# FFN1's weights in a ring of three pieces, and keys over 384 tokens ahead of the SSM input

## The chip, the cores and the metric

The kernel runs on the 8 cores of one Trainium2 chip. Each core gets the whole sequence, rotated so that its own 64 tokens stand first, and all the weights; it writes the output of its own tokens. The cores exchange nothing. The metric is the device time in microseconds (us) of the slowest core. Cores 0 to 3 are one die, 4 to 7 the other.

## The reference, cut to what matters

One layer of a macaron block over T = 16 meta tokens + 512 tokens, width 1024, all in float32:

```
h = h + 0.5 * swiglu(rmsnorm(h), gate, up, down)            # FFN1, width 2816
q, k, v, u, g_s, g_a = split(rmsnorm(h) @ w_in)             # 16 query heads, 4 key heads of 64; u is 512 wide
y_attn = windowed_gqa(q, k, v, sink)                        # |t - s| <= 128, meta keys seen by all
y_ssm  = ssm_branch(u, ...)                                 # S5 scan in both directions, + D*u, GELU, GLU
h = h + (sigmoid(g_s) * (y_ssm @ w_s) + sigmoid(g_a) * (y_attn @ w_a)) @ w_out
h = h + 0.5 * swiglu(rmsnorm(h), gate2, up2, down2)         # FFN2
out = rmsnorm(h)[:, 16:]
```

FFN1, the norm behind it, u, k and v need all tokens (the scan runs over the whole sequence). Everything behind them is needed for a core's own 64 tokens only. Of the keys, the own tokens can see the 64 own ones, 128 to either side and the 16 meta tokens, wherever the rotation has put them.

## The kernel before, in words

**Weights.** All weights come in 100 chunks of up to 1 MB, numbered in the order of use: c = 0 to 37 are FFN1 (per half 11 up-steps, whose chunk holds gate and up weights of 128 columns, and 8 down-steps); 38 and 39 are u (C_U); 40 to 43 the own queries (C_Q); 44 the keys (C_K); 45 the values (C_V); 46 to 53 the gates; 54 the GLU; then the branches, the output and, from 65 on, FFN2. The sync engine's queue (SP) issues their loads strictly in the order of the program. A function slots() gives each chunk a buffer and the chunk that must be done with it (BEFORE); weight_chunk waits for that (`chunk_done`) and then issues the load. The ring has SLOTS = 4 pieces; three more buffers (added) open when all state kernels are kept in memory (all_kept), others later, when their space comes free. Chunks of FFN1, u, k and v may only use the ring.

**Full-token steps.** For 528 tokens every weight and input is split in a high and a low part, both fp32r, and three products are summed. ScalarE (ACT, split_hi) writes the high part of a chunk in one of two buffers wh, VectorE (DVE, split_lo) the low part in ring_lo. stand() goes over 8 or 11 pieces of the contraction, 3 products each, in two halves of 264 columns. Chunk c + 1 is split while c runs on TensorE (PE). Each engine works through its own list; a wait holds up all that is behind it.

**From FFN1 to the mixer.** The program of PE is: u from chunk 38 (two banks), with sum_squares(1) between; then spread_rstd(1), which waits for the diagonals that DVE makes (token_diag) from POOL's rstd; then u from chunk 39; the own queries (four chunks, own_chunk(0, k)); keys(0); the queries turned (turn_own); ssm_input(0); keys(1); ssm_input(1); values; ssm_input(2), and so on. DVE has split_lo of chunk 39 ahead of token_var(1) and token_diag(1). u is written to memory (u_regroup) by ACT's queue and read back in another order (U), by ACT for the first half and by POOL for the second; ssm_input needs it. keys(a) computes 528 columns; the scores pick the 384 they need in three pieces (key_pieces). The values of the middle tile come from xk, a copy of the needed tokens that DVE makes.

**Own-token steps.** These stream the weights in plain float32 from their buffers: 64 tokens stand, the weights flow through in 512 columns. A buffer is free when its chunk is done. The scans of the SSM are DVE's: scan(i) for four blocks of channels, with states_ahead(i) between; the softmax follows in DVE's list.

Of the kernel before, what the change touches and what calls it, by code (L numbers as in the profile page):

```python
# [28 lines left out]
P = 128  # L29
# [36 lines left out]
CW = 2048  # L66
LOAD = 32
SLOTS, ADDED, MORE = 4, 3, 6
TILES = HEADS // 2
# [63 lines left out]
def ssm_slots(c):  # L133
# [5 lines left out]

S_ADDED = SLOTS  # L140
S_HI = S_ADDED + ADDED
# [6 lines left out]

OPENED = {S_HI: C_K, S_HI + 1: C_V, S_X: C_V, S_KEYS: C_GLU,
          **{n: C_U - 4 for n in range(S_ADDED, S_HI)}, **{n: C_GATE + 3 for n in range(S_MORE, S_SCAN)},  # L150
# [55 lines left out]
def build(nc, tokens, key_distance, ssm_mask, ffn1_norm, ffn1_w_gate, ffn1_w_up, ffn1_w_down, mix_norm, w_in,  # L206
# [3 lines left out]
    with ExitStack() as ctx:  # L210
# [32 lines left out]
        with ExitStack() as s0:  # L243
            ring = sb("ring", [P, SLOTS, CW], stack=s0)
        ring_lo = sb("ring_lo", [P, SLOTS, CW], F32R)
        with ExitStack() as s0:
# [24 lines left out]
        diag = sb("diag", [P, FULL + 1, P])  # L271
        rk = diag[0:1, 0, :]
        raw_row = diag[:].rearrange("p t n -> p (t n)")
# [66 lines left out]
        with ExitStack() as s2:  # L340
            sb("to_kern", [P, 2 * GB * P], stack=s2)
            xk = [sb(f"xk_{n}", [P, KD, P], F32R, s2) for n in ("hi", "lo")]
        with ExitStack() as s2:
# [51 lines left out]
        ev_ready, tr_mm, gates_ev, gates_sig = sem("ev_ready"), sem("tr_mm"), sem("gates_ev"), sem("gates_sig")  # L395
        (s_mm, biased, negm_ready, exp_done, p_ready, t_mm, pt_act, xk_ready, rk_mm, rk_ready, pv_mm, yas_ready, dist_in) = (
            sem(n) for n in ("s_mm", "biased", "negm_ready", "exp_done", "p_ready", "t_mm", "pt_act", "xk_ready", "rk_mm", "rk_ready",
                             "pv_mm", "yas_ready", "dist_in"))
# [46 lines left out]
        def of_keys(row):  # L445

            blocks = row[..., AHEAD:KEYS - WINDOW].rearrange("p (b n) -> p b n", n=META)
            return row[..., 0:AHEAD], blocks, row[..., KEYS - WINDOW:KEYS]

        def words(c):  # L450
# [44 lines left out]
        def _(sp):  # L495
# [54 lines left out]
            for j in (0, 1):  # L550
                c = C_U + j
                weight_chunk(c, [cols_of(c, 0, 2 * P, win, 0, KD, COL_U + 2 * j * P)])
                if j == 0:
                    for c in range(C_Q, C_Q + ADDED):
                        own_weights(c)
            own_weights(C_Q + ADDED)
            weight_chunk(C_K, [cols_of(C_K, 0, 2 * P, win, 0, KD, COL_K)])
# [256 lines left out]
        def _(pe):  # L814
# [227 lines left out]
            def value_tile(t):  # L1042
                bank, o = value_at(t)
                back = slice(T - WINDOW, T)
                of_hi, of_lo = ((xh[:, :, 0:P], xl[:, :, 0:P]), xk, (xh[:, :, back], xl[:, :, back]))[t]
                for k in range(KD):
# [58 lines left out]
            def scores(t):  # L1105
# [4 lines left out]
                a, rp = t // 4, t % 2  # L1110
                for n in range(3):
                    for b in (0, 1):
                        part = slice(b * DH, (b + 1) * DH)
                        ins = pe.matmul(of_keys(PS[:, score_bank(t + 2 * b), 0:KEYS])[n],
                                        qT[part, a, 2 * rp:2 * rp + 2, :].rearrange("p r n -> p (r n)"),
                                        key_pieces(kT[part, a])[n], start=True, stop=True)
                ins.then_inc(s_mm, 2)
# [22 lines left out]
            def keys(a):  # L1140

                stand(2 * a, C_K, a, KD, xh, xl, every=2).then_inc(chunk_done if a else k_mm, 1)

            pe.wait_ge(xo_ready, 1)
            pe.wait_ge(u_ready, 2)
            for k in range(4):
                own_chunk(0, k)
            chunk_ready(C_K)
            keys(0)
            turn_own(0)  # L1150
            turn_own(1)
            pe.wait_ge(u_ready, KS)
            pe.wait_ge(k_ready, 1)
            ssm_input(0)
            keys(1)
            ssm_input(1)
            chunk_ready(C_V)
            pe.wait_ge(q_ready, 2)
            pe.wait_ge(xk_ready, 1)
            for n, row in enumerate((rk, rstd_b[0:1, T - WINDOW:T])):  # L1160
                ins = pe.matmul(PS[:, 5, 256 + n:257 + n], row, ones[0:1, 0:1], start=True, stop=True)
            ins.then_inc(rk_mm, 1)
# [138 lines left out]
        def _(act):  # L1301
# [166 lines left out]
            regroup_out(2)  # L1468
            split_hi(C_V)
            regroup_out(3)  # L1470
            all_kept(act)
# [100 lines left out]
        def _(ve):  # L1572
# [263 lines left out]
            ve.tensor_copy(rk[:, 0:OWN], rstd_b[0:1, P:AHEAD])  # L1836
            ve.tensor_copy(rk[:, OWN:P].rearrange("p (b n) -> p b n", n=META), key_pieces(rstd_b[0:1])[1]
                           ).then_inc(xk_ready, 1)
# [4 lines left out]
            split_lo(C_V)  # L1843

            def key_half(a):
# [3 lines left out]
                else:  # L1849
                    ve.wait_ge(k_mm, 1)  # L1850
                ve.tensor_tensor(in_halves(kT[:, a]), pair_of(2 * a), in_halves(rstd_b[:]), ALU.mult
                                 ).then_inc(k_ready, 1)

            key_half(0)

            def scan(i):
# [25 lines left out]
            def states_ahead(i):  # L1882

                par = i % 2
                ve.wait_ge(sx_ready, i + 1)
                if i == 0:
                    ve.wait_ge(chunk_done, C_V + 1)
                after(ve, y_mm, i)
# [6 lines left out]
            scan(0)  # L1895
            key_half(1)
            for i in range(1, KS):
# [166 lines left out]
```

## Time and profile before

| | us |
|---|---|
| median of 3 runs | 664.15 (662.13 to 681.18) |
| profiled execution, its own time | 664.04 |
| its span, first to last instruction, core 0 (the slowest) | 662.3 |
| outside the span | 1.7 |
| PE busy | 617.9 (93%) |
| DVE busy | 389.8 (59%) |
| ACT busy | 180.0 (27%) |
| POOL busy | 118.6 (18%) |
| q1, the queue with the weights: bytes, share of the 16 DMA engines | 100.15 MB, 50.4% |

The profile is one execution on the slowest core; times count from the start of the span. The share of an engine is a mean over stages: FFN1 takes about 430 us of the span, the mixer goes to about 585 us, FFN2 is the rest.

### The profile page before, as it was taken

To read this page: it belongs to the slowest core of one execution; us is meant where nothing else is said; L and a number is where in the kernel's file an instruction comes from. 1 tells how busy PE (TensorE), PEld (TensorE's weight loads), DVE (VectorE), ACT (ScalarE), POOL (GpSimd) and SP (SyncE) were. 2 spreads that over 40 slices of the span, in tenths; PEclk is the share of its full clock that TensorE was granted. 3 is DMA by queue.
4 is the path that set the end of the run, shared out by engine and by line. 5 is a ranking of instruction groups with operands and counts; after the bars stand their busy time and mean duration, and the time that the engine had idled before them with its cause. 6 is when DMAs were issued, how large, how long until landed. Compare 5 with 4: busy or idle time off the path is not lost.

```text
span 662.3 us, 13210 instructions; the slowest of 8 cores (655.2 to 662.3 us)
## 1 busy us (share of the span) xinstructions
PE 617.9 (93%) x5781; PEld 543.2 (82%) x5781; DVE 389.8 (59%) x595; ACT 180.0 (27%) x257; POOL 118.6 (18%) x259
## 2 busy tenths in 40 slices
PE   4899999999999999999999899999799796999985
PEld 4899999999999999999999899998596554334532
DVE  3845358775678646884857767535189986132111
ACT  3735232133121223124222143321123225310000
POOL 2378991300020002000000000020063310000000
PEclk9899999999999999999999899999899798999998
DMA  8635253343346624425213123877979999999992
GB/s 223 165 85 125 65 121 72 66 118 118 79 104 164 190 65 116 127 70 168 63 46 121 54 81 88 254 215 215 321 209 320 329 331 328 333 326 330 340 328 90
DMA packets 104793, 115.30 MB, mean 174 GB/s; under 512 B 13184, under 2 KB 85120, under 8 KB 103968
## 3 DMA queue, kind: packets, MB, share of 16 engines
q1 hardware_dynamic: 92560, 100.15, 50.4%
q0 software_dynamic: 3296, 12.60, 6.1%
q10 hardware_dynamic: 8880, 1.71, 1.5%
q8 instruction: 45, 0.74, 0.5%
q14 instruction: 12, 0.10, 0.1%
HBM read 107.60 MB, written 6.85 MB: 173 GB/s over the span
## 4 chain that ended last, share of the span: by engine, by line
PE 72%; issue 12%; DVE 8%; DMA 6%; ACT 1%; ACTq 1%; POOLq 0%; POOL 0%; DVEq 0%; SPq 0%
PE PS L833 61%; PE PS L853 4%; DMA U<-u_regroup 3%; DMA eb<-phase_kept 2%; DVE sin_ L1869 1%; DVE kern L1892 1%; DMA x_nat<-in_tokens 1%; PE PS L908 1%; DMA u_regroup<-scan_tmp 1%; PE PS L843 1%; PE PS L923 1%; PE PS L1077 1%; DVE scan_tmp L1579 1%; ACTq L1459 0%; PE PS L1123 0%
## 5 line engine op out<-in xcount | busy, mean ns | idle before, releaser
L833 PE MATMUL PS<-xh,wh 128*128 128x264 f32 x800 | 165.2, 288 | 2.6 <-DVE ring_lo L1792 1.9
L833 PE MATMUL PS<-xh,ring_lo 128*128 128x264 f32 x800 | 164.2, 287 | 0.0
L833 PE MATMUL PS<-xl,wh 128*128 128x264 f32 x800 | 164.2, 287 | 0.0
L833 PEld LDWEIGHTS PS<-xh,wh 128*128 128x128 f32 x800 | 125.5, 190 | 4.4 <-issue 3.3
L833 PEld LDWEIGHTS PS<-xh,ring_lo 128*128 128x128 f32 x800 | 125.1, 190 | 0.0
L833 PEld LDWEIGHTS PS<-xl,wh 128*128 128x128 f32 x800 | 124.9, 190 | 0.0
L1594 DVE TENSOR_TENSOR ring_lo<-ring,wh 128x2048 fp32r<-128x2048 f32 (+1 forms) x41 | 83.4, 2034 | 29.2 <-ACT wh L1308 29.0
L1308 ACT ACTIVATE wh<-ring 128x2048 fp32r<-128x2048 f32 (+1 forms) x41 | 69.6, 1697 | 54.2 <-PE PS L833 39.8
L833 PE MATMUL PS<-gh,wh 128*128 128x264 f32 x352 | 72.7, 288 | 3.5 <-issue 3.5
L833 PE MATMUL PS<-gl,wh 128*128 128x264 f32 x352 | 72.6, 288 | 0.0
L833 PE MATMUL PS<-gh,ring_lo 128*128 128x264 f32 x352 | 72.1, 286 | 0.0
L833 PEld LDWEIGHTS PS<-gh,wh 128*128 128x128 f32 x352 | 55.2, 191 | 4.3 <-issue 4.3
L833 PEld LDWEIGHTS PS<-gh,ring_lo 128*128 128x128 f32 x352 | 55.4, 191 | 0.0
L833 PEld LDWEIGHTS PS<-gl,wh 128*128 128x128 f32 x352 | 55.0, 190 | 0.0
L1397 ACT ACTIVATE t<-t 128x528 f32<-128x528 f32 x22 | 14.2, 646 | 116.7 <-DVE t L1751 116.7
L1754 DVE TENSOR_TENSOR t<-PS,rstd_b 128x528 f32<-128x528 f32 x22 | 15.5, 704 | 44.1 <-PE PS L833 44.1
L1770 DVE SCALAR_TENSOR_TENSOR hT<-PS,hT 128x528 f32<-128x528 f32 x16 | 11.3, 707 | 30.6 <-PE PS L833 30.1
L1402 ACT ACTIVATE gh<-t 128x528 fp32r<-128x528 f32 x22 | 14.2, 646 | 51.7 <-DVE t L1758 51.7
L1325 ACT ACTIVATE xh<-hT,gains 128x528 fp32r<-128x528 f32 x16 | 11.8, 738 | 54.7 <-DVE hT L1770 46.9
L1760 DVE TENSOR_TENSOR gl<-t,gh 128x528 fp32r<-128x528 f32 x22 | 15.8, 720 | 15.7 <-ACT gh L1402 15.7
L810 POOL TENSOR_TENSOR rstd_o<-var_o,expo 128x1 f32<-128x1 f32 x2 | 1.1, 570 | 122.6 <-DVE var_o L1965 122.6
L864 PEld LDWEIGHTS PS<-fold,x_area 128*64 128x64 f32 x384 | 14.8, 138 | 9.5 <-issue 5.3
(312 smaller groups left out, 808.5 us busy)
## 6 DMA issues: line engine op xcount, KB each, us to landing
ring<-in_ffn_w_gate SPq DMA_DIRECT2D x22, 512.0 KB, 12.4
ring<-in_ffn_w_up SPq DMA_DIRECT2D x22, 512.0 KB
ring<-in_w_in SPq DMA_DIRECT2D x9, 1024.0 KB
ring<-in_ffn_w_down SPq DMA_DIRECT2D x16, 384.0 KB
ring<-in_ffn_w_down SPq DMA_DIRECT2D x16, 320.0 KB
added<-in_w_in SPq DMA_DIRECT2D x4, 1024.0 KB
more<-in_ffn_w_gate SPq DMA_DIRECT2D x4, 1024.0 KB
w_kept<-w POOLq DMA_DIRECT2D x3, 1024.0 KB, 5.2
```

Of the source, the lines that this page charges most:

```text
L833: ins = pe.matmul(PS[:, bank + a, 0:HALF], w[:, cols], xt[:, k, a * HALF:(a + 1) * HALF], start=k == 0 and n == 0, stop=k == nk - 1 and n ...
L843: ins = pe.matmul(PS[half_of(k), bank, :], x(k), raw(c)[:, k * 512:(k + 1) * 512], start=first and k < 2, stop=last and k >= nk - 2)
L853: ins = pe.matmul(PS[half_of(k), bank, o:o + cols.stop - cols.start], x(2 * k0 + k), raw(c)[:, k * width + cols.start:k * width + cols.sto ...
L864: ins = pe.matmul(PS[half_of(h), TR_BANK[b], o:o + OWN], (ev_q if b < B_GATE else ev)[:, b % 2, cols], fold[:], start=True, stop=True)
L1308: act.activation(hi(c)[:, 0:words(c)], raw(c)[:, 0:words(c)], ACT.Copy).then_inc(w_hi, 1)
L1325: act.activation(xh[:, k, :], hT[:, k, :], ACT.Copy, scale=gains[:, n, k:k + 1]).then_inc(norms[n]["xh_ready"], 1)
L1397: act.activation(t1[:, b], t1[:, b], ACT.Silu).then_inc(silu_done, 1)
L1402: act.activation(gh[:, f % FH, :], t2[:, b], ACT.Copy).then_inc(gh_ready, 1)
L1594: ve.tensor_tensor(left(c)[:, 0:words(c)], raw(c)[:, 0:words(c)], as_f32(hi(c)[:, 0:words(c)]), ALU.subtract).then_inc(w_lo, 1)
L1754: ve.tensor_tensor(in_halves(t2[:, b]), pair_of(4 * b + 2), in_halves(rstd_b[:]), ALU.mult).then_inc(up_scaled, 1)
L1760: ve.tensor_tensor(gl[:, f % FH, :], t2[:, b], as_f32(gh[:, f % FH, :]), ALU.subtract).then_inc(gl_ready, 1)
L1770: ve.scalar_tensor_tensor(out=h, in0=pair_of(down_bank(half, m)), scalar=0.5, in1=h, op0=ALU.mult, op1=ALU.add).then_inc(down_added, 1)
```

## The change

SLOTS goes from 4 to 3: FFN1's, u's, k's and v's chunks use three pieces of the ring. The fourth piece is slot 3; it is open from C_U - 5 for own-token weights. SP's order becomes 38, 40, 41, 42, 43, 39, 44, 45 (it was 38, 40, 41, 42, 39, 43, 44, 45). Chunk 39 now waits for chunk 36 (it was 35), chunk 38 for 35 (it was 34), in general a chunk of FFN1 for the third before it and not the fourth. The first own chunk, 40, no longer waits for all_kept.

The tokens whose keys are needed are put together in place: three blocks of 16 and the last 128, in xh by ACT (two copies behind split_hi of chunk 45, ahead of regroup_out(3)), in xl and rstd_b by DVE (behind the last u tile). keys(a) then is one matmul of 384 columns per product, and both are ahead of ssm_input(0). The xk copies and their waits go; key_half(1) moves ahead of scan(0) and writes 384 columns. The scores take one matmul where they took three.

```diff
-SLOTS, ADDED, MORE = 4, 3, 6
+SLOTS, ADDED, MORE = 3, 3, 6
-S_ADDED = SLOTS
+S_ADDED = SLOTS + 1
-OPENED = {S_HI: C_K, S_HI + 1: C_V, S_X: C_V, S_KEYS: C_GLU,
+OPENED = {SLOTS: C_U - 5, S_HI: C_K, S_HI + 1: C_V, S_X: C_V, S_KEYS: C_GLU,
...
+        def blocks_together(row):
+
+            blocks = row[:, :, AHEAD + OWN:AHEAD + BLOCKS * OWN].rearrange("p k (b n) -> p k b n", n=OWN)[:, :, :, 0:META]
+            return row[:, :, AHEAD + META:KEYS - WINDOW].rearrange("p k (b n) -> p k b n", n=META), blocks
+
+        def window_together(row):
+
+            return row[:, :, KEYS - WINDOW:KEYS], row[:, :, T - WINDOW:T]
...
                 if j == 0:
-                    for c in range(C_Q, C_Q + ADDED):
+                    for c in range(C_Q, C_Q + 1 + ADDED):
                         own_weights(c)
-            own_weights(C_Q + ADDED)
...
-                stand(2 * a, C_K, a, KD, xh, xl, every=2).then_inc(chunk_done if a else k_mm, 1)
+                for k in range(KD):
+                    cols = slice((a + 2 * k) * P, (a + 2 * k + 1) * P)
+                    for n, (w, xt) in enumerate(((hi(C_K), xh), (hi(C_K), xl), (left(C_K), xh))):
+                        ins = pe.matmul(PS[:, 2 * a, 0:KEYS], w[:, cols], xt[:, k, 0:KEYS],
+                                        start=k == 0 and n == 0, stop=k == KD - 1 and n == 2)
+                ins.then_inc(chunk_done if a else k_mm, 1)
...
             chunk_ready(C_K)
+            pe.wait_ge(keys_hi, 2)
+            pe.wait_ge(keys_lo, 2)
             keys(0)
             turn_own(0)
             turn_own(1)
+            keys(1)
             pe.wait_ge(u_ready, KS)
             pe.wait_ge(k_ready, 1)
             ssm_input(0)
-            keys(1)
             ssm_input(1)
...
             split_hi(C_V)
+            act.wait_ge(chunk_done, C_U + 2)
+            act.activation(*blocks_together(xh), ACT.Copy).then_inc(keys_hi, 1)
+            act.wait_ge(keys_hi, 1)
+            act.activation(*window_together(xh), ACT.Copy).then_inc(keys_hi, 1)
             regroup_out(3)
...
-            for dst, src in zip(xk, (xh, xl)):
-                ve.tensor_copy(dst[:, :, 0:OWN], src[:, :, P:AHEAD])
-                blocks = src[:, :, AHEAD:AHEAD + BLOCKS * OWN].rearrange("p k (b n) -> p k b n", n=OWN)[:, :, :, 0:META]
-                ve.tensor_copy(dst[:, :, OWN:P].rearrange("p k (b n) -> p k b n", n=META), blocks)
...
+            ve.tensor_copy(*blocks_together(xl))
+            ve.wait_ge(u_ready, KS)
+            ve.tensor_copy(*blocks_together(rstd_b[:].unsqueeze(1))).then_inc(keys_lo, 1)
+            ve.wait_ge(keys_lo, 1)
+            ve.tensor_copy(*window_together(xl))
+            ve.tensor_copy(*window_together(rstd_b[:].unsqueeze(1))).then_inc(keys_lo, 1)
             split_lo(C_V)
...
             key_half(0)
+            key_half(1)
...
             scan(0)
-            key_half(1)
```

## Rows read from the trace of the kernel before

**Rows 1.** The page's 40 slices of 16.56 us: DMA share in tenths.
```profile
DMA  8635253343346624425213123877979999999992
```
**Rows 2.** Span and mean granted TensorE clock, cores 0 and 1.
```profile
core 0: 662.3 us, clock 0.978
core 1: 655.9 us, clock 0.987
```
**Rows 3.** PE's waits from 615 us, core 0: us in total, times, longest.
```profile
PE PS L1265 <- DMA more_in<-in_ffn_w_down: 1.5, 1, 1.5
...
PE PS L1265 <- DMA more<-in_ffn_w_down: 1.0, 1, 1.0
```
**Rows 4.** Windows of core 0: us, each engine's busy us, PEclk, DMA share, GB/s.
```profile
477.80:483.40 5.60, 5.55 (x73) 5.45 (x74) 0.40 (x1) 2.53 (x6) 1.43 (x3) 0.51 0.56 213
...
480.00:490.00 10.00, 10.00 (x132) 9.74 (x131) 6.89 (x8) 2.88 (x7) 7.95 (x12) 0.84 0.55 132
488.00:640.00 152.00, 136.89 (x1684) 79.54 (x1682) 81.32 (x167) 34.73 (x83) 19.12 (x24) 0.97 0.99 328
```
**Rows 5.** PE in order of time, core 0: start, us, instructions [idle before, releaser].
```profile
459.12 3.65 PE L853 MATMUL PS<-added,sums 128*64 128x512 f32 x16
...
466.14 0.51 PE L833 MATMUL PS<-xh,wh 128*128 128x264 f32 x2
...
472.18 1.15 PE L864 MATMUL PS<-fold,q_area 128*64 128x64 f32 x32
477.85 3.79 PE L1077 MATMUL PS<-U,w 128*64 128x66 f32 x64 [4.52 <-DMA U<-u_regroup]
...
649.22 4.34 PE L1265 MATMUL PS<-ring,ggs 128*64 128x512 f32 x16 [0.56 <-DMA ring<-in_ffn_w_down]
```
**Rows 6.** The same view of core 1.
```profile
458.25 1.94 PE L853 MATMUL PS<-added,sums 128*64 128x512 f32 x8
...
472.29 2.04 PE L1077 MATMUL PS<-U,w 128*64 128x66 f32 x64
...
642.86 4.28 PE L1265 MATMUL PS<-ring,ggs 128*64 128x512 f32 x16 [1.89 <-DMA ring<-in_ffn_w_down]
```
**Rows 7.** The same windows view of core 1.
```profile
480.00:490.00 10.00, 10.00 (x132) 9.77 (x131) 9.75 (x19) 2.55 (x6) 1.96 (x5) 1.00 1.02 370
```
**Rows 8.** SP's issues, core 0, in order of time.
```profile
414.31 0.94 SPq L512 DMA_DIRECT2D added<-in_w_in  x2
...
416.30 8.42 SPq L512 DMA_DIRECT2D ring<-in_w_in  x2
```
**Rows 9.** The windows view of core 0, near the end of FFN1.
```profile
416.00:427.00 11.00, 11.00 (x93) 11.00 (x92) 4.95 (x6) 4.47 (x6) 0.00 (x0) 1.00 0.93 271
```
**Rows 10.** ACT, DVE and PE in order of time, core 0, around chunk 39.
```profile
434.97 1.92 ACT L1308 ACTIVATE wh<-ring 128x2048 fp32r<-128x2048 f32 x1 [0.58 <-DMA ring<-in_w_in]
441.95 0.36 DVE L1624 TENSOR_SCALAR diag<-ident,rcol 16x16 f32<-16x16 f32 x1
445.05 1.05 PE L880 MATMUL PS<-diag,ones 128*128 128x128 f32 x8
```
**Rows 11.** ACT's queue, core 0: u written and read back.
```profile
450.67 0.61 ACTq L1452 DMA_DIRECT2D u_regroup<-scan_tmp  x1
457.03 4.57 ACTq L1459 DMA_DIRECT2D U<-u_regroup  x8
```
**Rows 12.** The chain that ended last, core 0: the last read of u.
```profile
460.39 17.33 DMA U<-u_regroup
```
**Rows 13.** DVE, core 0: the second half of the keys.
```profile
492.67 0.71 DVE L1851 TENSOR_TENSOR kT<-PS,rstd_b 128x528 f32<-128x528 f32 x1
```
**Rows 14.** Windows of core 0 in FFN1: behind an up-chunk's issue at 59.36, a down-chunk's at 347.04.
```profile
61.00:67.00 6.00, 6.00 (x52) 6.00 (x51) 3.62 (x3) 2.95 (x3) 5.17 (x11) 1.00 0.69 170
...
352.00:360.00 8.00, 8.00 (x68) 8.00 (x67) 7.93 (x10) 0.00 (x0) 0.14 (x1) 1.00 0.02 5
```
**Rows 15.** The page's DMA issues: KB each, median us to landing.
```profile
ring<-in_ffn_w_gate SPq DMA_DIRECT2D x22, 512.0 KB, 12.4
```

More of the change, by code:

```diff
@@ L243, in build @@
         with ExitStack() as s0:
-            ring = sb("ring", [P, SLOTS, CW], stack=s0)
-        ring_lo = sb("ring_lo", [P, SLOTS, CW], F32R)
+            ring = sb("ring", [P, SLOTS + 1, CW], stack=s0)
+        ring_lo = sb("ring_lo", [P, SLOTS + 1, CW], F32R)
         with ExitStack() as s0:
@@ L271, in build @@
         diag = sb("diag", [P, FULL + 1, P])
-        rk = diag[0:1, 0, :]
         raw_row = diag[:].rearrange("p t n -> p (t n)")
@@ L340, in build @@
         with ExitStack() as s2:
-            sb("to_kern", [P, 2 * GB * P], stack=s2)
-            xk = [sb(f"xk_{n}", [P, KD, P], F32R, s2) for n in ("hi", "lo")]
-        with ExitStack() as s2:
             more_in = sb("more_in", [P, 2, CW], stack=s2)
@@ L395, in build @@
         ev_ready, tr_mm, gates_ev, gates_sig = sem("ev_ready"), sem("tr_mm"), sem("gates_ev"), sem("gates_sig")
-        (s_mm, biased, negm_ready, exp_done, p_ready, t_mm, pt_act, xk_ready, rk_mm, rk_ready, pv_mm, yas_ready, dist_in) = (
-            sem(n) for n in ("s_mm", "biased", "negm_ready", "exp_done", "p_ready", "t_mm", "pt_act", "xk_ready", "rk_mm", "rk_ready",
+        (s_mm, biased, negm_ready, exp_done, p_ready, t_mm, pt_act, keys_hi, keys_lo, rk_mm, rk_ready, pv_mm, yas_ready, dist_in) = (
+            sem(n) for n in ("s_mm", "biased", "negm_ready", "exp_done", "p_ready", "t_mm", "pt_act", "keys_hi", "keys_lo", "rk_mm", "rk_ready",
                              "pv_mm", "yas_ready", "dist_in"))
@@ L1043, in value_tile @@
                 bank, o = value_at(t)
-                back = slice(T - WINDOW, T)
-                of_hi, of_lo = ((xh[:, :, 0:P], xl[:, :, 0:P]), xk, (xh[:, :, back], xl[:, :, back]))[t]
+                of_hi, of_lo = xh[:, :, tile(t)], xl[:, :, tile(t)]
                 for k in range(KD):
@@ L1110, in scores @@
                 a, rp = t // 4, t % 2
[L1111 to L1116, printed above, removed]
+                for b in (0, 1):
+                    part = slice(b * DH, (b + 1) * DH)
+                    ins = pe.matmul(PS[:, score_bank(t + 2 * b), 0:KEYS],
+                                    qT[part, a, 2 * rp:2 * rp + 2, :].rearrange("p r n -> p (r n)"),
+                                    kT[part, a, 0:KEYS], start=True, stop=True)
                 ins.then_inc(s_mm, 2)
@@ L1158, in _ @@
             pe.wait_ge(q_ready, 2)
-            pe.wait_ge(xk_ready, 1)
-            for n, row in enumerate((rk, rstd_b[0:1, T - WINDOW:T])):
-                ins = pe.matmul(PS[:, 5, 256 + n:257 + n], row, ones[0:1, 0:1], start=True, stop=True)
+            for n in (0, 1):
+                ins = pe.matmul(PS[:, 5, 256 + n:257 + n], rstd_b[0:1, tile(n + 1)], ones[0:1, 0:1], start=True, stop=True)
             ins.then_inc(rk_mm, 1)
@@ L1831, in _ @@
             split_lo(C_K)
-            for dst, src in zip(xk, (xh, xl)):
-                ve.tensor_copy(dst[:, :, 0:OWN], src[:, :, P:AHEAD])
-                blocks = src[:, :, AHEAD:AHEAD + BLOCKS * OWN].rearrange("p k (b n) -> p k b n", n=OWN)[:, :, :, 0:META]
-                ve.tensor_copy(dst[:, :, OWN:P].rearrange("p k (b n) -> p k b n", n=META), blocks)
-            ve.tensor_copy(rk[:, 0:OWN], rstd_b[0:1, P:AHEAD])
-            ve.tensor_copy(rk[:, OWN:P].rearrange("p (b n) -> p b n", n=META), key_pieces(rstd_b[0:1])[1]
-                           ).then_inc(xk_ready, 1)
             ve.wait_ge(u_mm, 2)
@@ L1842, in _ @@
             u_tile(3)
+            ve.tensor_copy(*blocks_together(xl))
[4 more added lines that the diff above has]
+            ve.tensor_copy(*window_together(rstd_b[:].unsqueeze(1))).then_inc(keys_lo, 1)
             split_lo(C_V)
+            ve.wait_ge(keys_lo, 2)
             def key_half(a):
@@ L1850, in key_half @@
                     ve.wait_ge(k_mm, 1)
-                ve.tensor_tensor(in_halves(kT[:, a]), pair_of(2 * a), in_halves(rstd_b[:]), ALU.mult
+                ve.tensor_tensor(kT[:, a, 0:KEYS], PS[:, 2 * a, 0:KEYS], rstd_b[:, 0:KEYS], ALU.mult
                                  ).then_inc(k_ready, 1)
             key_half(0)
+            key_half(1)
             def scan(i):
```

2 lines of the change are left out of this document (removed).

## The prediction

> **What bounds the kernel now.** I read the page's 40 slices first, then the spans of the cores, then the waits and windows of the end, and last the order of time between FFN1 and the scans. In the slices [rows 1] DMA is busy for a third to a half of FFN1 and then, from about slice 26 on, at nine tenths or more to the end, with one dip in the thirtieth slice (480 to 497 us). The windows put figures on it [rows 4]: a share of 0.99 at 328 GB/s from 488 to 640, and 0.55 from 480 to 490. So FFN1 is bound by PE (two thirds of the time), and everything behind it runs on a knife's edge between PE's and DVE's chain and the stream of weights: at the very end PE waits for FFN2's last weights, 1.5 and 1.0 us in the two longest waits [rows 3]. Both must get shorter for the end to come sooner.
>
> The cores differ by more than 6 us [rows 2], and the slowest counts. Core 0 begins its own queries at 459.12 and core 1 at 458.25, 0.87 apart [rows 5, 6]. Then core 0 reaches ssm_input(0) at 472.18 + 1.15 = 473.3 and waits 4.52 us for the regrouped u; after this idle time its clock is at 0.51, half speed, for 5.6 us [rows 4, 5]. Core 1 has u in time and starts at 472.29 [rows 6]. Core 0 ends its last weights' matmuls at 649.22 + 4.34 = 653.6 [rows 5], which is the span less 8.7; core 1 at 642.86 + 4.28 = 647.1 [rows 6], the span less 8.8. From the own queries to there core 1 takes 188.9 us and core 0 194.4. The 5.5 us between them are the late u: reads of u are issued by ACT at 457.03, behind a write of 6.3 us, and the weights freed by the own queries come among them [rows 11, 5]. On core 1 DMA has no hole from 480 to 490 (share 1.02) [rows 7].
>
> **The change part by part.** The sum is made against the profiled execution (span 662.3, own time 664.04, 1.7 outside; the median of the runs, 664.15, is the same), on core 0.
>
> *Ring of three in FFN1: 0.* A chunk's load now starts one chunk later. An up-chunk issued at 59.36 is landed by 67 (the share is 0.69 from 61 to 67), a down-chunk issued at 347.04 by 352 (share 0.02 behind it) [rows 14]: 8 and 5 us. 96 matmuls at 0.1225 us (48 of them are the 5.9 us of keys(0), rows 5) make an up-step 11.8 us, 66 make a down-step 8.1 us. The load starts at the beginning of the step before the one that splits it, so it may take 11.8 or 8.1 us before ACT can wait at all, and the split has most of another step before PE needs it. The cover is that spare step; gone, each us costs a us in every step.
>
> *Chunk 39: +4.3.* This is the part that I think costs. SP issued 40 and 41 at 414.31, 42 behind them, and 39 at 416.30, with chunk 43 8.4 us later in the same row [rows 8]. ACT could split 39 only at 434.97, and it was waiting for that very load [rows 10]: four chunks, 4.19 MB, took 20.6 us from the first issue. Now 38 waits for chunk 35 and so goes at 416.30 (that is when 39 went), 40 to 43 follow, and 39 comes at 424.3, sixth in the queue: 6.29 MB from 416.30. At the 271 GB/s of the same stage [rows 9] they take 23.2 us and land at 439.5. The four chunks at that rate would have been 15.5 us and took 20.6, so 5.1 us are start and a lag of single DMA engines; with all of it 39 lands at 444.6. I take the middle, 442, as the lag was seen with another chunk close behind and now only 44 follows. Behind the landing stand ACT's split, DVE's split_lo, token_var, POOL's rstd and token_diag, one after another in their lists: 434.95 to 441.95 + 0.36 = 442.3, 7.4 us. PE wants the diagonals at 445.05 [rows 10], so 39 may land by 437.7 at no cost; 442 costs 4.3. The bounds: 6.29 MB at the best long rate, 328 GB/s [rows 4], land at 435.5, cost 0; at the mean rate of the four chunks they land at 447.2, cost 9.5. Behind PE in this wait are the second half of u, the own queries and all else; the writes of u wait too, since rstd comes late.
>
> *The clock behind this stall: +2.0.* After 4.52 us of idle PE ran 5.6 us at 0.51 [rows 4, 5], which loses 2.7; some 0.7 of that would lie over the wait for rstd_b, so 2.0. Without a stall it is 0, with a long one 2.7. The Trainium skill, page "TensorE: Matmul & The Clock Gate", section "Part 1: The HAM clock gate", says that an idle array falls back to half its rate and gets the full one only by renewed work. By that rule a single wait ahead of dense work is dearer than its length; the sum by rows alone would be 663.1 if the clock stayed up and is 665.1 with the fall.
>
> *u is no longer waited for: -5.5.* The reads of u started 2.1 us before the own queries on core 0 [rows 5, 11]. With 39 late, writes of u and own queries move by the same amount, but the writes meet an almost empty DMA (the loads that fill it in rows 9 will have been issued long before), so I expect the reads some 5 us ahead of the first own weights. Also PE comes later: own queries 7.0 us, two times keys, turns 1.15. A matmul of 384 columns lies between 264 at 0.1225 and 512 at about 0.22 (16 in 3.65), so 0.17; 24 are 4.15 us where 48 took 5.9. ssm_input(0) thus stands 7.0 + 4.15 + 1.15 + 4.15 + 0.15 = 16.6 us behind the first own matmul; u came at 18.7. Core 0 then behaves like core 1, which is worth the 5.5.
>
> *Keys first, on a core without late u: +0.3.* Against core 1 (14.0 us to ssm_input(0)) the order costs 2.6 us of PE; DVE gets back 0.6 as key_half(1) goes from between the scans (its 0.71 less the overlap) [rows 13]. The 2.0 net lie under the 3 us that such a core waits for weights at the end (1.89 of them in rows 6), as long as DMA is not late too: 0.3 for interplay. Chunk 51, freed by keys(1), goes 13 us sooner and fills the hole of 480 to 490 (4.5 us) on core 0; that is part of the 5.5 and can't be had twice.
>
> *Copies: 0.* ACT copies 384 and 1024 elements behind its split of 45, about 1.5 us by the 1.92 us for 2048 [rows 10]; it is done about when the own queries end. regroup_out(3) is behind them, 3.7 us later; POOL waits for that and has phases_in(2) behind it. The cover is that the first half of u no longer stands in the way; if it is gone, scan(2) waits 1 to 3 us. The scores save four short matmuls a tile, under DVE's softmax: 0.
>
> Sum: 662.3 + 4.3 + 2.0 - 5.5 + 0.3 = 663.4, with 1.7 outside 665.1.
>
> **The rivals.** *A, chunk 39 in time.* If DMA runs at its best rate, no stall and no cold clock: 662.3 - 5.5 + 0.3 + 1.7 = 658.8. For it: core 1 splits the chunk without any wait now. Against it: two MB more than now would have to land by nearly the same time. *B, late u stays.* The reads may meet weights again. The Trainium skill, page "DMA: Bandwidth & Descriptors", section "Queues, rings and completion order", says that an engine takes turns between its queues packet by packet; so reads in small pieces are thinned out among big weight packets as soon as these are there. The trace has u's last read landing 17.33 us after 460.39, its issue [rows 12]. Of the gain only 18.7 - 16.6 = 2.1 us would be left: 665.1 + 3.4 = 668.5; with scan(2) waiting as well, 670. *C, slower: the ring of three starves FFN1.* The place is split_hi in the down-steps: a load must land, be split in 1.4 + 1.6 us and be there within two steps, 16.2 us. It decides from a landing of 13.2 us on; the profile's page has one landing for such loads, 12.4, the first's, behind the input's own 2 MB [rows 15]. At 15 us each of the 14 down-chunks in the steady ring costs 1.8: 25 us, 690. Against it stand the 5 to 8 us of rows 14. *D, the change moves nothing:* the stall on one side and the gain on the other are about equal, which is near my sum anyway.
>
> **How the numbers follow.** My case (stall and gain both there) 0.55, its own range 661.5 (landing at 440) to 668.4 (landing at 444.6, full loss of clock); A 0.22; B 0.16; C 0.04; a gain beyond A, from DMA and DVE chains falling together, 0.03. The range 658.5 to 670.5 leaves out C, the far end of B and the gains beyond A. A difference of 2% (13.3 us) is about what a measurement tells from no change. Faster by that would need 651: 0.02. Slower means over 677.4, C or a stall at its bound with B on top: 0.05. Within: 0.93.
>
> **What would show it.** ACT's split of chunk 39 waits for DMA and ends past 440, and PE stands idle before spread_rstd (about 449); if that idle is under 1 us, A is right. PE should have no idle time on DMA before ssm_input(0) on any core, and the spans of the cores should lie closer together than 7 us. 24 matmuls of keys should take 4.1 us. DMA's share from 480 to 490 should be over 0.8 on core 0. FFN1 should end at the same time as now; if u's first matmul is over 2 us later, C is at work. I'd be wrong if PE's wait for the last weights grew by more than 3 us, as I take the stream to be no later than on core 1.

## The result, and the profile after

The changed kernel takes 671.16 us (median of 4 runs, 670.15 to 678.11) against 665.38 for the kernel before beside it: a ratio of 1.0133, 95% interval 1.0086 to 1.0181. That is 6 us over the forecast of 665.1 and 0.7 over the top of the range; the change makes the kernel slower by 0.9 to 1.8%, which is less than the 2% that the prediction took for a clear difference. The profiled execution has an own time of 671.25 us, 7.2 more than before, and its slowest core is now core 3. Some executions of any kernel here are disturbed on one die, with longer times there; they are left out of the ratios, a kernel with too few others has its lowest time given and no ratio, and of a disturbed profile only the cores of the other die are read.

The spans of the cores after, beside [rows 2]:
```profile
core 0: 668.0 us, clock 0.973
...
core 3: 669.5 us, clock 0.980
...
core 6: 659.0 us, clock 0.975
```
They lie 10.5 us apart, not closer together. Four views show where the time went. First ACT, core 0, its splits of chunks 38 and 39, the answer to [rows 10]:
```profile
427.90 1.92 ACT L1316 ACTIVATE wh<-ring 128x2048 fp32r<-128x2048 f32 x1 [2.31 <-DMA ring<-in_w_in]
443.54 1.92 ACT L1316 ACTIVATE wh<-ring 128x2048 fp32r<-128x2048 f32 x1 [9.47 <-DMA ring<-in_w_in]
```
Chunk 39 was waited for 9.47 us and split 8.6 us later than before; ACT waits 2.31 us for chunk 38 as well, which had been there before. Then DVE on the same core:
```profile
445.49 2.29 DVE L1606 TENSOR_TENSOR ring_lo<-ring,wh 128x2048 fp32r<-128x2048 f32 x1 [9.66 <-ACT wh L1316]
447.70 0.16 DVE L1627 TENSOR_SCALAR var<-PS 128x4 f32<-128x4 f32 x1
...
450.47 0.36 DVE L1636 TENSOR_SCALAR diag<-ident,rcol 16x16 f32<-16x16 f32 x1
```
The variance and the diagonals of the norm need nothing of chunk 39, but stand behind its low part in the list. And PE in order of time, core 0, the answer to [rows 5]:
```profile
432.40 0.48 PE L837 MATMUL PS<-xh,wh 128*128 128x264 f32 x2 [0.84 <-DVE ring_lo L1606]
...
450.89 2.08 PE L884 MATMUL PS<-diag,ones 128*128 128x128 f32 x8 [5.41 <-DVE diag L1636]
454.26 0.81 PE L837 MATMUL PS<-xh,wh 128*128 128x264 f32 x2 [0.76 <-ACT rstd_b L1345]
...
467.60 1.94 PE L857 MATMUL PS<-ring,sums 128*64 128x512 f32 x8
...
484.50 2.10 PE L1080 MATMUL PS<-U,w 128*64 128x66 f32 x64
```
PE idles 0.84 us before chunk 38, 5.41 before spread_rstd, and its own queries begin at 467.60 instead of 459.12. The last line has no bracket: PE no longer waits for u. The windows of core 0 behind the stall:
```profile
450.90:460.60 9.70, 8.94 (x50) 8.61 (x51) 4.88 (x7) 2.58 (x3) 1.51 (x5) 0.66 0.90 319
...
450.90:457.30 6.40, 5.64 (x24) 5.31 (x25) 3.03 (x6) 0.77 (x3) 1.51 (x5) 0.50 0.92 304
```
The granted clock was 0.50, the lower of its two levels (1.2 and 2.4 GHz), from 450.90 to 457.30, and 0.66 on average over the 9.7 us. From spread_rstd to the own queries it is 16.7 us where it was 14.07, so the fall costs 2.6.

The second place lies behind. Windows of core 3, up to FFN2:
```profile
532.00:537.00 5.00, 2.06 (x72) 1.25 (x68) 3.66 (x9) 0.00 (x0) 0.77 (x2) 0.93 1.02 400
537.00:540.00 3.00, 3.00 (x10) 0.76 (x8) 2.82 (x7) 0.00 (x0) 1.15 (x2) 0.55 0.47 188
540.00:543.00 3.00, 3.00 (x116) 2.56 (x116) 2.65 (x10) 0.80 (x3) 0.00 (x0) 1.00 0.03 4
546.00:640.00 94.00, 85.69 (x765) 41.66 (x763) 30.91 (x73) 20.51 (x49) 0.58 (x1) 0.98 0.99 328
```
The old hole of DMA, 480 to 490 [rows 4], is gone (share 1.02 on core 0, 1.00 to 1.03 from 478 to 494 on the eight cores), and another stands at 537 to 543: SP had issued all that fits and waited for the next buffers. Every core has one between 531 and 544. It is not new in kind, as core 3 of the kernel before shows:
```profile
534.00:539.00 5.00, 5.00 (x134) 3.34 (x132) 4.47 (x14) 0.80 (x3) 0.32 (x1) 0.93 0.12 39
```
But there no other core has a hole as deep. The longest waits of PE for weights at the end, core 3, beside [rows 3]:
```profile
PE PS L1273 <- DMA added<-in_ffn_w_down: 3.3, 2, 1.8
```

I set both kernels side by side by stage, as means over the eight cores. "Own queries" is the start of PE's first own-query matmul; the SSM stage goes from there to the end of DVE's scans; the wait is the sum of PE's waits for DMA in FFN2's down-steps; the last column goes from the own queries to PE's last down matmul.

| kernel (profiled run) | own queries at | to the first scan | SSM stage | wait | to the last down matmul |
|---|---|---|---|---|---|
| before | 457.7 | 17.8 to 23.9 | 72.3 | 3.1 | 191.6 |
| changed | 465.0 | 20.74 | 72.2 | 3.5 | 191.4 |
| ring of three alone | 465.2 | 17.84 | 70.1 | 5.1 | 191.8 |
| changed, keys(1) behind | 465.0 | 16.22 | 68.3 | 4.4 | 188.8 |
| changed, norm first (second run) | 458.4 | 20.7 to 26.6 | 74.6 | 4.3 | 194.7 |
| ring of four, norm first, keys(1) behind | 456.9 | 16.2 to 20.3 | 70.1 | 5.2 | 191.5 |

On average the own queries begin 7.3 us later and nothing behind them is won. What was won by u being there (on cores 0, 3 and 6) was lost elsewhere.

### The profile page after: what moved, and what is told of

It reads as the page before. It is cut to its first block, busy times and chain, and to the rows that moved or that the text cites. A ratio compares the mean times of both kernels' runs of the same rounds, so it can differ in the third digit from the quotient of the medians.

```text
span 669.5 us, 13050 instructions; the slowest of 8 cores (659.0 to 669.5 us)
## 1 busy us (share of the span) xinstructions
PE 615.2 (92%) x5701; PEld 534.4 (80%) x5701; DVE 389.4 (58%) x593; ACT 181.5 (27%) x259; POOL 120.8 (18%) x259
## 4 chain that ended last, share of the span: by engine, by line
PE 60%; issue 24%; DVE 11%; ACT 2%; DMA 1%; POOL 0%; POOLq 0%; DVEq 0%; SPq 0%; ACTq 0%
PE PS L837 48%; PE PS L857 5%; DVE sin_ L1882 2%; PE PS L1147 1%; DVE kern L1903 1%; DMA x_nat<-in_tokens 1%; PE PS L847 1%; DVE scan_tmp L1591 1%; PE PS L912 1%; DVE scan_tmp L1599 1%; DVE scan_tmp L1597 1%; DVE tu L1887 1%; PE PS L868 1%; PE PS L927 1%; DVE scan_tmp L1598 0%
## 5 line engine op out<-in xcount | busy, mean ns | idle before, releaser
L837 PE MATMUL PS<-xh,wh 128*128 128x264 f32 x768 | 158.7, 288 | 5.4 <-DVE ring_lo L1804 2.7
L837 PE MATMUL PS<-xl,wh 128*128 128x264 f32 x768 | 157.5, 286 | 0.0
L837 PE MATMUL PS<-xh,ring_lo 128*128 128x264 f32 x768 | 157.3, 286 | 0.0
L837 PEld LDWEIGHTS PS<-xh,wh 128*128 128x128 f32 x768 | 120.3, 190 | 6.7 <-issue 5.0
L837 PEld LDWEIGHTS PS<-xl,wh 128*128 128x128 f32 x768 | 120.0, 190 | 0.0
L837 PEld LDWEIGHTS PS<-xh,ring_lo 128*128 128x128 f32 x768 | 119.8, 190 | 0.0
```

What stands on the lines that cost most here:

```text
L837: ins = pe.matmul(PS[:, bank + a, 0:HALF], w[:, cols], xt[:, k, a * HALF:(a + 1) * HALF], start=k == 0 and n == 0, stop=k == nk - 1 and n ...
```

## The experiments

Theory Q: chunks 38 and 39 are issued 7.3 us later because of the ring, 39 behind the own weights; the stall passes through DVE's list and costs all that is lost. Its rival H: the stream runs dry ahead of y_mm (the last matmuls of the SSM's output) because the keys' half frees buffers and gives no new ones; that sets the end.

**Which half is it?** The keys' half alone: ring of four and the old order of the weights.
```diff
-SLOTS, ADDED, MORE = 3, 3, 6
+SLOTS, ADDED, MORE = 4, 3, 6
...
-                    for c in range(C_Q, C_Q + 1 + ADDED):
+                    for c in range(C_Q, C_Q + ADDED):
...
+            own_weights(C_Q + ADDED)
```


> Only the keys' half of the change: ring of four pieces and SP's order as in the kernel before; keys over 384 tokens, both ahead of ssm_input(0). Theory Q: chunk 39 is in time, own queries at 456 to 459 as before, spread_rstd without a stall. On cores with u in time, ssm_input(0) 16.9 us behind the own queries (it was 14.0), on cores with late u about as before (15.7 to 18.7). Time between 659 and 665, ratio to the kernel before 0.993 to 1.0. Rival K: time 668 or more. Second question, why u was never waited for in the changed kernel: if that was the stall's doing (reads of u 4.5 us ahead of the own weights), some cores wait for u here again by 1 to 2 us; if the keys' order alone did it, none does.

Measured: ratio 0.9995 (0.9922 to 1.0069). Core 1, ACT's split of chunk 39:
```profile
431.58 1.90 ACT L1317 ACTIVATE wh<-ring 128x2048 fp32r<-128x2048 f32 x1
```
No wait; own queries at 456.39. Cores 0, 1, 4 and 5 do not wait for u, so the new order of the keys is enough for that. The hole before y_mm is there (share 0.50 from 532 to 537 on core 0). By the ratio this half makes no slower kernel, but the interval leaves room for 0.7%, half of what the whole change loses; H is not excluded by it.

The ring's half alone: the kernel before with SLOTS = 3 and the new order of the weights.
```diff
-SLOTS, ADDED, MORE = 4, 3, 6
+SLOTS, ADDED, MORE = 3, 3, 6
...
-                    for c in range(C_Q, C_Q + ADDED):
+                    for c in range(C_Q, C_Q + 1 + ADDED):
```


> Only the ring's half: the kernel before with a ring of three, the fourth piece for own tokens and SP's order 38, 40, 41, 42, 43, 39; keys over 528 tokens and their order as before. Theory Q: the stall at chunk 39 is there (ACT waits 5 to 10 us, own queries at 461 to 468), u is not waited for or less than 1 us, time 667 to 672. Rival R expects the same time but with waits for loads in the steps of FFN1 as well, its end 1 us or more later than in the kernel before; by Q the first matmul of u from chunk 38 is at most 1 us later. Rival K: within 2 us of the kernel before.

Measured: 672.03 at the lowest. PE, core 2:
```profile
449.56 2.07 PE L879 MATMUL PS<-diag,ones 128*128 128x128 f32 x8 [5.20 <-DVE diag L1623]
```
This half alone is about as slow as the changed kernel, as far as this one time can tell: own queries at 465.2 on average, as there. No core waits for u here either, with the keys in their old order.

**Is it the one MB more ahead of 39?** Chunk 43 put behind 39 again, the ring of three kept: SP issues 38, 40, 41, 42, 39, 43.
```diff
-                    for c in range(C_Q, C_Q + 1 + ADDED):
+                    for c in range(C_Q, C_Q + ADDED):
                         own_weights(c)
+            own_weights(C_Q + ADDED)
```


> The changed kernel with SP's old order: chunk 43 behind 39, so 38, 40, 41, 42, 39, 43. Ring of three, the fourth piece and the keys stay. Theory Q (queue order): on all cores of the changed kernel ACT waited 5 to 10 us for chunk 39, which lay behind four own chunks. With one MB less ahead of it, it should land some 3.5 to 4 us sooner (about 439.5 on core 0 and not 443.5), so about half to two thirds of the stall ahead of spread_rstd goes, and the clock's fall with it: own queries at about 461 to 463 on core 0 and not 467.6; time 664 to 667. Rival R (the ring of three itself is late, its loads too few ahead): the order changes nothing, own queries past 466, time 670 to 672. Rival K (the keys ahead of the SSM input cost it): time within 1 us of the changed kernel too, but own queries sooner.

Measured: 674.61 at the lowest. The split of 39 is at 434.4 to 444.5 over the cores, with waits of 3.2 to 9.5 us, where the changed kernel has 436.9 to 443.9 and 5.2 to 9.8. So Q in its first form, that the one MB more makes the delay, fell. What is left is that 38 and 39 are issued later (38 at 415.5 and not 408.25, 39 at 423.6 and not 416.3, on core 0), both now inside the burst.

**39 ahead of the own weights.** SP issues 38, 39, 40 to 43.
```diff
-                if j == 0:
-                    for c in range(C_Q, C_Q + 1 + ADDED):
-                        own_weights(c)
+            for c in range(C_Q, C_Q + 1 + ADDED):
+                own_weights(c)
```


> The changed kernel with SP's order 38, 39, 40 to 43: chunk 39 still waits for chunk 36 (ring of three), but none of the own chunks is ahead of it. With chunk 43 behind 39 (38, 40, 41, 42, 39) nothing was gained, so the first form of theory Q (the one MB more ahead of it) fell. Theory Q2 (39 is issued 8 us later by the ring of three, and then lies in a queue that the own chunks fill): 39 lands 6 to 9 us behind its issue, at 430 to 433, no wait at the split, spread_rstd at 442 to 445, own queries at 456 to 459; time 661 to 665. Rival R2 (the late issue alone is enough, what is in the queue does not matter): lands at 438 to 444 as before, own queries past 461, 668 to 672.

Measured: 681.08 at the lowest. ACT, core 2:
```profile
434.78 1.92 ACT L1315 ACTIVATE wh<-ring 128x2048 fp32r<-128x2048 f32 x1 [2.00 <-DMA ring<-in_w_in]
...
458.60 1.91 ACT L1315 ACTIVATE wh<-ring 128x2048 fp32r<-128x2048 f32 x1 [13.08 <-DMA ring<-in_w_in]
458.63 0.34 ACTq L1459 DMA_DIRECT2D u_regroup<-scan_tmp  x1
466.07 9.62 ACTq L1466 DMA_DIRECT2D U<-u_regroup  x8
```
Chunk 39 comes with waits of 0 to 3.4 us, though it is issued as late as in the changed kernel (422.72 on this core, 422.17 there): spread_rstd has no stall on any core. So the late issue alone does not make the stall; it takes the own weights ahead of 39 as well. But the own weights now stand behind SP's wait for chunk 39's buffer. SP's issues of chunks 41 to 44 here, core 2:
```profile
423.92 4.11 SPq L517 DMA_DIRECT2D added<-in_w_in  x2
428.19 2.30 SPq L517 DMA_DIRECT2D prm<-in_w_in  x1
430.75 16.62 SPq L517 DMA_DIRECT2D ring<-in_w_in  x2
```
and of 41 to 43 in the changed kernel, same core:
```profile
415.34 1.02 SPq L517 DMA_DIRECT2D added<-in_w_in  x2
416.52 0.52 SPq L517 DMA_DIRECT2D prm<-in_w_in  x1
```
Chunk 44 (the keys) now follows right behind them: ACT waits 13.08 us for it, and behind that wait in ACT's list stand the second write of u and its reads. PE then idles before keys(0), as its waits show:
```profile
PE PS L1146 <- ACT xh L1480: 15.8, 1, 15.8
```
None of the three orders tried is without a stall; this one moves it from chunk 39 to chunk 44. With the norm first and the gate's chunk early as well, in one kernel, it was no better:

> The changed kernel with three edits: 39 ahead of the own chunks, the norm's variance and diagonals ahead of split_lo of 39 on DVE, own_chunk(2, 1) early on TensorE. By Q2 and H together own queries at 456 to 459, no hole of DMA near 535, time 657 to 662, the best of all so far. If only one of them is true, 661 to 668.

Measured: 690.57 at the lowest; DMA's share from 478 to 494 was 0.5 to 0.6 on cores 1, 4, 5 and 6, where ssm_input(0) came 32 us or more behind the own queries. Both theories missed the new wait.

**Does the stall pass through DVE's list?** The changed kernel with the norm's steps ahead of the low part of 39:
```diff
-            split_lo(C_U + 1)
             token_var(1)
             token_diag(1)
+            split_lo(C_U + 1)
```


> The changed kernel with one edit in DVE's list: token_var(1) and token_diag(1) ahead of split_lo of chunk 39, where they were behind it. SP's order stays, so chunk 39 lands as late as in the changed kernel (ACT's split of it at 437 to 443.9). Theory Q with the list as the link: PE no longer waits for the diagonals; spread_rstd at 442 to 445, the wait moves to the third u tile, which needs the low part of 39 (landing + 4.2) and on the late cores starts 1 to 3 us late instead of 8.5. Own queries at 458 to 463; time 663 to 667. If PE's wait is not by way of DVE's list but by the weights alone, nothing changes: 670 to 672.

Measured: 680.19 at the lowest. On cores 0 to 5 chunk 39 is as late as ever (splits at 437 to 444), and the own queries start at 456 to 461. To have a ratio, it was timed again:

> The changed kernel with the token norm's variance and diagonals on DVE ahead of the low part of chunk 39, timed again, since its first runs gave no undisturbed time. The stall goes through DVE's list: spread_rstd at about 442 to 447, own queries 456 to 461 instead of 461 to 468, the chain behind them as in the changed kernel (191.5 us on average), so 666 to 668 us. Theory S: 670 to 672, since the weights of the last stage come no earlier than before.

Measured: ratio 1.0029 (1.0000 to 1.0058); the changed kernel had 1.0133. PE, core 0:
```profile
445.83 1.05 PE L884 MATMUL PS<-diag,ones 128*128 128x128 f32 x8
...
459.88 1.94 PE L857 MATMUL PS<-ring,sums 128*64 128x512 f32 x8
...
481.80 3.26 PE L1080 MATMUL PS<-U,w 128*64 128x66 f32 x64 [4.21 <-DMA U<-u_regroup]
```
ACT's split of 39 was at 443.15 here, within 0.4 us of the changed kernel's; the stall is gone all the same, and the clock's fall with it (14.05 us from the first line to the second). So the link through DVE's list is shown, and it is worth about 1% of the time. Theory S, that the end would not move, fell, but half of it is true: on average over the cores PE's own queries come 6.7 us sooner and its last down matmul 3.4. The last line shows one thing that took the rest: with PE 7.7 us sooner, u is late again on cores 0, 6 and 7 (in the first profile of the same kernel it was not late on cores 0 to 5), and these cores take 196.8 to 198.7 us from the own queries to the end where the others take 191.0 to 194.1.

**Is keys first dear?** The changed kernel with keys(1) and its half put back behind ssm_input(0) and scan(0), still over 384 columns:
```diff
             turn_own(1)
-            keys(1)
...
             ssm_input(0)
+            keys(1)
             ssm_input(1)
...
             key_half(0)
-            key_half(1)
...
             scan(0)
+            key_half(1)
```


> The changed kernel with keys(1) and its half on DVE put back behind ssm_input(0) and scan(0); the ring of three, the 384 columns and everything else stay. Theory P (having keys(1) ahead of the SSM input costs its own length): the first scan of the SSM, in the changed kernel 20.74 us behind the first own query on every core, falls to 16 to 17 us on cores where u is there, the end of the SSM stage from 72.2 to about 69, and the time from 671.2 to 668 to 669.5. Theory S (behind the SSM input the stream of weights sets the end, whatever PE does earlier): the stage gets shorter just so, but PE's waits for the last weights grow by as much, and the time stays at 670.5 to 672. If u is not there on time (waits of 1 to 4 us ahead of ssm_input(0)), the gain is what is left over: the wait for u then takes the place of keys(1).

Measured: ratio 1.0066 (1.0020 to 1.0111). First scan at 16.22 on all cores, SSM stage 68.3. PE in the changed kernel (core 0):
```profile
488.45 2.09 PE L1080 MATMUL PS<-U,w1b 128*64 128x66 f32 x64 [1.86 <-ACT sin_ L1502]
```
and with keys(1) behind (core 6):
```profile
487.67 2.09 PE L1080 MATMUL PS<-U,w1b 128*64 128x66 f32 x64
```
keys(1) used to fill this 1.86 us of idle time and now pushes all scans by its 4.4. The stage is 3.9 us shorter with it behind, the way from the own queries to the end 2.6; of the 1.3 between them 0.9 are longer waits for the last weights. So it is mostly theory P, with a third for S. The intervals of the two kernels' ratios overlap; the stages are the better evidence. This kernel also has no hole of DMA from 532 to 543 on seven of its cores (shares of 0.82 or more in each of three stretches), so theory H has a part of the 2.6 us for all that this run can tell.

Both cures together, on the ring of three:

> The same as the kernel with keys(1) behind ssm_input(0), and besides the token norm's variance and diagonals on DVE ahead of the low part of chunk 39. Theory P with the stall through DVE's list: spread_rstd 4 to 5 us earlier, the own queries 14.1 us behind it and not 16.8, the SSM input soon enough to find u late: waits for u of 1 to 5 us come back on some cores; 664 to 667 us. Theory S: waits for the last weights grow, 669 to 671.

Measured: ratio 1.0035 (0.9998 to 1.0073), no better than norm first alone. PE stands 4.5 us sooner at ssm_input(0), and on core 6 waits 9.02 us for u, on core 5 4.47. The slowest of cores 2 to 7 is core 4, with another wait:
```profile
479.90 0.66 PE L1147 MATMUL PS<-xh,wh 128*128 128x384 f32 x1 [13.79 <-ACT xh L1481]
```
L1481 is the second copy for the keys. ACT made it at 478.59 only: in its list stand ahead of it a write of u, whose issue took 9.19 us from 466.94 on, and the split of chunk 45. So the copies, which cost nothing in the changed kernel, stand on PE's way here, as they did with 39 ahead of the own weights.

The time is that of the slowest core, and this hides something. I took the mean of the eight cores' spans over the runs in which every core's clock was 0.96 or more, against the kernel before in the same session:

| kernel | mean span | kernel before | runs |
|---|---|---|---|
| changed | 664.2 | 658.1 | 3 and 1 |
| ring of three alone | 665.7 | 660.2 | 1 and 6 |
| keys' half alone | 661.7 | 660.2 | 4 and 6 |
| changed, norm first | 660.3 | 658.3 | 8 and 23 |
| changed, keys(1) behind | 662.0 | 658.3 | 5 and 23 |
| changed, both cures | 658.6 | 658.3 | 5 and 23 |

By this measure the ring's half costs 5.5 us, the keys' half 1.5, and the two cures together bring back all but 0.3. The time stays where it was, as one or two cores of an execution meet such a wait, for u or for the copies, and the slowest core sets it; whether every execution has one is open, as only the profiled one can be read.

**One buffer earlier for the hole.** The changed kernel with own_chunk(2, 1) right behind own_chunk(2, 0):
```diff
             own_chunk(2, 0)
+            own_chunk(2, 1)
             ssm_output(2)
             scores(1)
-            own_chunk(2, 1)
```


> The changed kernel with own_chunk(2, 1) on TensorE right behind own_chunk(2, 0), ahead of ssm_output(2) and scores(1). This frees the buffer for chunk 63 some 8 to 10 us sooner. Theory H (the stream of weights runs dry): in the changed kernel DMA stood idle for 2 to 5 us between 537 and 543 since SP waited for that buffer and then for the last ssm_output; one more MB there, 3.2 us, fills it. Own queries unchanged (461 to 468), the time from the own queries to the end of FFN2's weights 1.5 to 3 us less than the 189 to 193.6 of the changed kernel; time 667.5 to 670. If the hole costs nothing (PE's chain sets the end), 671 to 672.

Measured: 671.31 at the lowest. All eight cores still show the hole (0.29 to 0.64 at the lowest, in stretches of three to five microseconds between 532 and 546). The wait for the last weights fell to 2.6 us on average, but the stage between the scans and FFN2 got 1.5 to 2.7 us longer on half of the cores. H is not settled by this: its cure did not fill the hole. What speaks against it as the main cause is the keys' half alone, which has the hole and whose ratio is 0.9995 (0.9922 to 1.0069).

The keys' half with norm first and the gate's chunk early, on the ring of four:

> The ring of four and the order of the kernel before, the keys' half of the change, the norm ahead of split_lo and own_chunk(2, 1) early. Own queries at 456 to 459 as in the kernel before. Compared with the last kernel this says what is left of the ring of three once its order is mended: by Q2 nothing, both within 1.5 us; time 657 to 662. The keys' half alone gave 0.9995 of the kernel before, with a hole of 1 to 2 us near 535; without the hole 0.990 to 0.997.

Measured: 668.38 at the lowest, where the keys' half alone had 663.97. In the profiles six cores take 193.6 us from the own queries to the last down matmul, against 195.3 on four cores of the keys' half alone, so a small gain behind the own queries is possible; the forecast of 657 to 662 missed.

**What is left when the dear parts are out.** Ring of four, old order of the weights, norm first, 384 columns with keys(1) behind:

> Ring of four and the old order of the weights (chunk 43 behind chunk 39), keys over 384 columns with keys(1) behind ssm_input(0), variance and diagonals ahead of the low part of chunk 39: the parts of the change that cost nothing by theory P. Theory P: no stall for 39, own queries at 456 to 458, u late on the cores where it was late before, keys(0) and keys(1) 1.6 us shorter each than before: 663 to 665 us against 665 for the kernel before. Theory S: 665 to 667, the waits for the last weights take the difference. Slower than 668 would speak against both.

Measured: ratio 1.0015 (0.9994 to 1.0037), 662.58 at the lowest. Own queries at 456.9 and shorter keys, but u late on cores 2, 5 and 7 (waits of 1.9 to 2.9 us) and 5.2 us of waits for the last weights, where the kernel before has 3.1. Here theory S holds: what PE gains, the stream takes. No version tried is shown to beat the kernel before.

## Why the prediction was wrong

**Ring of three in FFN1, 0: right.** SP's issue that waits for chunk 35 stands at 416.30 before [rows 8] and at 415.53 after, so FFN1 runs no later. Rival C did not come: in the changed kernel's profile the only wait of ACT for a ring load between 20 and 425 us is one of 6.80 us on core 3 at 214, and PE lost nothing by it. But the term stopped at chunk 37: chunk 38's load came together with the burst and cost another 0.84 us on core 0 and 1.51 on core 3, which no term had.

**Chunk 39, +4.3: the mechanism was right, the size was not.** On cores 0, 3, 5 and 7 all links are there, in order, as forecast: landing past 440, ACT, DVE's list, PE idle before spread_rstd at "about 449" (450.1 to 451.3). On the other four the landing is at 436.9 to 439.2, with 1.7 to 2.9 us of idle time. The landing was put at 442 and was 443.54 on core 0, so spread_rstd came 5.8 us later and not 4.3. I had taken 271 GB/s for the rate, a mean over 11 us that begin 2 us behind that kernel's burst. Now the windows from 416 to 421 of four cores show this:
```profile
core 2: us, PE busy (x) PEld busy (x) DVE busy (x) ACT busy (x) POOL busy (x), PEclk, DMA share, GB/s
416.00:421.00 5.00, 5.00 (x43) 5.00 (x42) 2.92 (x3) 1.51 (x2) 0.00 (x0) 1.00 0.99 335
...
core 3: us, PE busy (x) PEld busy (x) DVE busy (x) ACT busy (x) POOL busy (x), PEclk, DMA share, GB/s
416.00:421.00 5.00, 5.00 (x44) 5.00 (x43) 3.14 (x4) 2.55 (x3) 0.00 (x0) 1.00 0.48 75
...
core 6: us, PE busy (x) PEld busy (x) DVE busy (x) ACT busy (x) POOL busy (x), PEclk, DMA share, GB/s
416.00:421.00 5.00, 5.00 (x44) 5.00 (x43) 2.19 (x2) 0.50 (x1) 0.00 (x0) 1.00 1.05 377
...
core 7: us, PE busy (x) PEld busy (x) DVE busy (x) ACT busy (x) POOL busy (x), PEclk, DMA share, GB/s
416.00:421.00 5.00, 5.00 (x43) 5.00 (x42) 2.92 (x3) 2.16 (x3) 0.00 (x0) 1.00 0.66 126
```
One core of each pair gets much more than the other, right where chunk 38 and the own weights are on the way. The slow one of each pair (0, 3, 5, 7) gets chunk 39 at 442.7 to 443.9, the fast one at 436.9 to 439.2. The slowest core sets the time, so the mean rate was the wrong one to take.

**The clock, +2.0: too small by 0.6.** The wait for rstd_b, 0.76 us in both kernels, does lie in the slow stretch, as forecast. But the stretch is longer: the clock stood at 0.50 for at least the 6.4 us from 450.90 to 457.30, where [rows 4] had 5.6 at 0.51, and the loss is 2.6. The Trainium skill, page "TensorE: Matmul & The Clock Gate", section "Part 1: The HAM clock gate", has an idle array fall to half its rate. The trace agrees: 0.50 behind 5.41 us of idle time, 1.00 before it, and with norm first, where the idle time is gone, 1.00 from 445.80 to 459.80.

**u no longer waited for, -5.5: the wait went, and the saving was spent by the next term.** No core waits for u, ACT's reads are issued 4.5 us ahead of the own weights (463.12 against 467.60; "some 5"), ssm_input(0) is 16.90 us behind (16.6 forecast; 24 key matmuls take 4.42 and not 4.15). The two reasons given, earlier reads and a later PE, are not both needed: with the ring's half alone no core waited for u, and with the keys' half alone none of the four that can be read. But the gain on core 0 in the SSM stage is 75.55 - 72.33 = 3.2, not 5.5 - 0.3.

**Keys first, +0.3: this step failed most.** I took the 2.0 us of net delay as hidden under the waits at the end, "as long as DMA is not late too". The size was right and the cover was not there: DMA is late too, as SP runs dry at 537 to 543 and the later own queries move the whole stream. On cores that had u in time the SSM stage goes from about 70.1 to 72.2, and the waits at the end stay. Core 0 needs 191.7 us from the own queries to the end, not the 189.2 of the forecast, and core 3, now the slowest, 193.6. Nor did I see that keys(1) had filled PE's idle time between two scans' inputs.

The miss adds up. For core 0: own queries 2.2 us later than forecast, and 2.5 behind them, 4.7 of span (668.0 against 663.4, less 0.1 of rounding). For core 3 another 1.5. The test "PE's wait for the last weights grows by more than 3 us" did not fire (3.2 to 4.2 on core 0): the stream and PE moved together, so the wait stayed and the end moved. It was the wrong witness; the time from the own queries to the end was the right one.

The text's own rivals: A is excluded (ACT waited over 5 us on all cores), B too (no wait for u), C too. D, nothing moves, was nearer in shape: two parts that cancel, and the stall on top.

## What to carry to other kernels

Before a buffer is taken from a ring that is deep enough in its steady state, look at the ring's last loads: there they meet the next stage's burst, and chunk 39, issued 7.3 us later with the own weights ahead of it, landed about 8 us later; with none of them ahead it was nearly in time, and the next load was late. In an engine's list, put what needs no weights ahead of what does; here that was worth 1% of the kernel. An engine that comes sooner to a transfer that has not landed gains nothing: both cures together, and norm first in one of its two profiles, brought the late u back on some cores. And where the slowest of several cores is the metric, look at their mean too, or a gain on most of them stays unseen.

## What was not expected of the hardware

In a burst of loads the two cores of a pair get unequal parts. In the changed kernel the pairs (0, 1), (2, 3), (4, 5), (6, 7) moved 186 and 294, 342 and 184, 301 and 183, 354 and 219 GB/s from 416 to 427, 480 to 573 a pair. In each pair the core that issued its burst first, by 0.5 to 1.7 us on its own span's clock, had the more, and the other had 75 to 126 GB/s from 416 to 421. The kernel before has the split too, only milder. From 416 to 427 it shows 271 to 309 GB/s on every core, but its burst is older by then. From 0.5 to 5.5 us behind the first issue of the burst, the pairs of the kernel before have 192 and 294, 300 and 199, 192 and 302, 177 and 301 GB/s, again with more for the first; cores 0 and 1:
```profile
core 0: us, PE busy (x) PEld busy (x) DVE busy (x) ACT busy (x) POOL busy (x), PEclk, DMA share, GB/s
414.81:419.81 5.00, 5.00 (x43) 5.00 (x43) 2.09 (x4) 2.55 (x3) 0.00 (x0) 1.00 0.63 192
...
core 1: us, PE busy (x) PEld busy (x) DVE busy (x) ACT busy (x) POOL busy (x), PEclk, DMA share, GB/s
413.94:418.94 5.00, 5.00 (x43) 5.00 (x42) 2.11 (x4) 2.55 (x3) 0.00 (x0) 1.00 0.90 294
```
With norm first and with keys(1) behind, most pairs split in the same way, but in three of the four pairs not always the same core lost. The Trainium skill, page "HBM Reference", section "Specifications (TRN2)", has the two cores of a pair share a memory's bandwidth, about 358 GB/s each when both stream. The unequal parts within pairs fit such a sharing and do not prove it, as no run here has one core of a pair idle; a pair had less than twice that figure. Why the first one keeps its lead was not tested.
